# One decoder-trunk layer on one core: 512-column w_out and gate products, partial router logits, filler products in the tail, and a later fold for the sample rows

### What does this kernel compute?

```python
def _ple(h, p, g, w_gate, w_proj):
    gate = jax.nn.sigmoid((_rmsnorm(h, g) @ w_gate).astype(jnp.float32))
    return h + (gate * (p @ w_proj).astype(jnp.float32)).astype(h.dtype)

def _mixer(...):
    ...
    merged = jnp.sum(gates * yb.astype(jnp.float32), axis=0).astype(a.dtype)
    return merged @ w_out, conv_new, k_new, v_new

def _moe(x, w_router, b_router, w_up, b_up, w_down, b_down):
    logits = x.astype(jnp.float32) @ w_router.astype(jnp.float32) + b_router.astype(jnp.float32)
    top_v, top_i = lax.top_k(logits, TOP_K)
    gate = jax.nn.softmax(top_v, axis=-1)
    ...

# one layer: 512 prompt rows and 32 sample rows, D_MODEL 1024, 32 experts of width 1024, top 4
h = h + mixer(rmsnorm(h, g_mix))
h = h + moe(rmsnorm(h, g_ffn))
h = ple(h, p, g_ple, w_ple_gate, w_ple)
y = rmsnorm(h, g_final)
```

### What does the change do?

The chunks of w_out and of the gate weights become quarters of 512 rows by 512 columns, and each product of a prompt tile writes 512 columns instead of 256. In the w_out stage the first halves (rows 0 to 511 of w_out) of tiles 0 and 1 are worked before their second halves. Logits of a prompt tile are computed in two steps: eight products with the router weights as the stationary side, in four column groups with a partial sum each, a ScalarE copy, and one product with the fold matrix. The turns and logits are put at other places among the products. In the tail, 14 filler products of 512 columns stand ahead of the turn of the first normed rows; the fold of the sample rows' squares, and the standard deviation and reciprocal that use it, stand after tile 3's work instead of tile 2's. Some pairs of semaphores become one (not shown).

```diff
@@ -62,7 +62,8 @@
 PAIRS = 4
 BR_CHUNKS = 3 * PAIRS
 WO_CHUNKS = 4
-WO_COL = [0, 2, 1, 3]
+KH = KT // 2
+WO_OF = [[0, 1], [2, 3]]
 NM = Z_CHUNKS + BR_CHUNKS + WO_CHUNKS
 UPC, DNC = 8, 4
 BLK = UPC + DNC
...
@@ -82,6 +83,7 @@
 
 TB = tiles_after(Z_CHUNKS + BR_CHUNKS - 1) + NT
 ROUT = 8
+FILL = 14
 X_SLOT = [0, 1, 2, 2, 3]
 R0S = 5
 
...
@@ -972,7 +974,7 @@
             def m_copy(i):
                 act.wait_ge(mtr, i + 1)
                 if i >= 2:
-                    act.wait_ge(lg_mm, i - 1)
+                    act.wait_ge(lg_part, i - 1)
                 if i < NT - 1:
                     nc.scalar.activation(hTf[:, i % 2, :], slot2(2), ACT.Copy).then_inc(mtr_ev, 1)
                 else:
...
@@ -980,11 +982,20 @@
                                          slot2(2)[:, 0:KT * TS].rearrange("p (b j t) -> p b j t", b=2, t=TS), ACT.Copy)\
                       .then_inc(mtr_ev, 1)
 
+            def lg_copy(i):
+
+                act.wait_ge(lg_part, i + 1)
+                if i >= 2:
+                    act.wait_ge(lg_mm, i - 1)
+                nc.scalar.activation(lgp[:, i % 2, :], ps[:, 6 + i % 2, P:2 * P], ACT.Copy).then_inc(lgp_ev, 1)
+
             for i in range(NT):
                 moe_stat(i)
                 if i == 0:
                     p_high()
                 m_copy(i)
+                if i < NT - 1:
+                    lg_copy(i)
                 if i == 1:
                     act.wait_ge(ple_in, 16)
                     nc.scalar.activation(pl_h[:], raw[3][:], ACT.Copy).then_inc(pl_hi, 1)
...
@@ -1153,7 +1164,7 @@
                     in_square(i + 3)
                 if i == 0:
                     in_std(3)
-                if i == 2:
+                if i == 3:
                     in_std(4)
             out_std(4)
             act.wait_ge(o_done, 9)
...
@@ -1492,10 +1503,12 @@
 
             for i in range(NT):
                 if i < NT - 1:
-                    add_out(i)
+                    if i != 1:
+                        add_out(i)
                     m_rows(i)
                 if i == 0:
                     p_low()
+                    add_out(1)
                 if i == NT - 2:
                     add_out(i + 1)
                 if i == NT - 1:
...
@@ -2117,42 +2130,53 @@
                     pe.wait_ge(ms_done, KT)
                     for k in range(KT):
                         for part in (wo_h, wo_l):
-                            for g in range(WO_CHUNKS):
-                                j = WO_COL[g]
-                                w = part[g][:].bitcast(F32).rearrange("p (k n) -> p k n", k=KT)
-                                ins = mmul(ps[TS * j:TS * j + TS, 0, 0:QD], mS[:, k, :], w[:, k, :],
+                            for j in range(4):
+                                w = part[WO_OF[k // KH][j // 2]][:].bitcast(F32).rearrange("p (k n) -> p k n", k=KH)
+                                ins = mmul(ps[TS * j:TS * j + TS, 0, 0:QD], mS[:, k, :],
+                                           w[:, k % KH, QD * (j % 2):QD * (j % 2) + QD],
                                            start=(k == 0 and part is wo_h), stop=(k == KT - 1 and part is wo_l))
                         if k == 2:
                             h_turn(i - 1)
+                        if k == 5:
+                            part_logits(i - 1)
                     ins.then_inc(tiles_done, 1)
                     logits(i - 1)
                     return
-                order = [(g, k) for g in range(WO_CHUNKS) for k in range(KT)]
+                order = [(g, KH * (g // 2) + k) for g in range(WO_CHUNKS) for k in range(KH)]
                 if i == 0:
 
 
                     pe.wait_ge(mg_step, 3 * (KT - 2) + 2)
-                    order.sort(key=lambda gk: (gk[0] >= 2, max(gk[1] - KT + 3, 0) if gk[0] < 2 else gk[0]))
+                    order = order[:2 * KH] + [(g, KH + k) for k in range(KH) for g in (2, 3)]
                 seen = 0
-                for n, (g, k) in enumerate(order):
+                for n in steps:
+                    g, k = order[n]
                     if i == 0:
                         if k + 1 > seen:
                             pe.wait_ge(mg_l, k + 1)
                             seen = k + 1
-                        if k == 0:
+                        if k % KH == 0:
                             pe.wait_ge(split_done, Z_CHUNKS + BR_CHUNKS + g + 1)
-                    w_h = wo_h[g][:].rearrange("p (k n) -> p k n", k=KT)
-                    w_l = wo_l[g][:].rearrange("p (k n) -> p k n", k=KT)
-                    col = 256 * WO_COL[g]
-                    ins = three(slot2(i % 2)[0:r, col:col + 256], mTh[:, k, tok], mTl[:, k, tok],
-                                w_h[:, k, :], w_l[:, k, :], k == 0, k == KT - 1)
-                    if i == 1 and n == 4:
+                    w_h = wo_h[g][:].rearrange("p (k n) -> p k n", k=KH)
+                    w_l = wo_l[g][:].rearrange("p (k n) -> p k n", k=KH)
+                    ins = three(ps[0:r, 2 * (i % 2) + g % 2, :], mTh[:, k, tok], mTl[:, k, tok],
+                                w_h[:, k % KH, :], w_l[:, k % KH, :], k == 0, k == KT - 1)
+                    if i == 0 and n == KT - 1:
+                        out_rows(1, range(KT))
+                    if i == 1 and n == KT + 1:
                         p_turn()
-                    if i and n == 15:
+                    if i == 2 and n == 2:
+                        part_logits(0)
+                    if i == 2 and n == 5:
+                        logits(0)
+                    if i and n == (14 if i == 1 else 7):
                         h_turn(i - 1)
-                    if i and n == 23:
+                    if i > 1 and n == 11:
+                        part_logits(i - 1)
+                    if i > 1 and n == 14:
                         logits(i - 1)
-                ins.then_inc(tiles_done, 1)
+                if n == 2 * KT - 1:
+                    ins.then_inc(tiles_done, 1)
 
             def p_turn():
 
...
@@ -2181,13 +2205,27 @@
                     ins = mmul(out[TS * j:TS * j + TS], fold[:], part, start=True, stop=True)
                 ins.then_inc(folded, 1)
 
-            def logits(i):
+            def part_logits(i):
+
                 pe.wait_ge(mtr_ev, i + 1)
                 if i == 0:
                     pe.wait_ge(wr_done, 1)
                     pe.wait_ge(tl_done, NT + 1)
                 if i >= 2:
                     pe.wait_ge(r_step, R0S + ROUT * (i - 2) + 1)
+                for k in (0, 4):
+                    for j in range(4):
+                        ins = mmul(ps[NEXP * j:NEXP * j + NEXP, 6 + i % 2, P:2 * P], wr[:, k + j, :],
+                                   hTf[:, i % 2, P * (k + j):P * (k + j) + P], start=(k == 0), stop=(k == 4))
+                ins.then_inc(lg_part, 1)
+
+            def logits(i):
+                if i < NT - 1:
+                    pe.wait_ge(lgp_ev, i + 1)
+                    mmul(ps[:, 6 + i % 2, 0:NEXP], lgp[:, i % 2, :], fold[:], start=True, stop=True).then_inc(lg_mm, 1)
+                    return
+                pe.wait_ge(mtr_ev, i + 1)
+                pe.wait_ge(r_step, R0S + ROUT * (i - 2) + 1)
                 r = ROWS[i]
                 for k in range(KT):
                     ins = mmul(ps[0:r, 6 + i % 2, 0:NEXP], hTf[:, i % 2, r * k:r * k + r], wr[:, k, :],
...
@@ -2219,7 +2257,9 @@
                 if halves[-1] == 1:
                     ins.then_inc(pp_mm, 1)
 
-            for i in range(NT):
+            out_rows(0)
+            out_rows(1, range(KT, 2 * KT))
+            for i in range(2, NT):
                 out_rows(i)
             pe.wait_ge(pl_lo, 1)
             project_ple(0)
...
@@ -2416,9 +2456,10 @@
                     pe.wait_ge(g_sig, 2 * (i - 1))
                     for k in range(KT):
                         for part in (gate_h, gate_l):
-                            for g in range(4):
-                                w = part[g][:].bitcast(F32).rearrange("p (k n) -> p k n", k=KT)
-                                ins = mmul(ps[TS * g:TS * g + TS, 2 * GATE_SLOT[i], 0:QD], nS[:, k, :], w[:, k, :],
+                            for j in range(4):
+                                w = part[2 * (j // 2) + k // KH][:].bitcast(F32).rearrange("p (k n) -> p k n", k=KH)
+                                ins = mmul(ps[TS * j:TS * j + TS, 2 * GATE_SLOT[i], 0:QD], nS[:, k, :],
+                                           w[:, k % KH, QD * (j % 2):QD * (j % 2) + QD],
                                            start=(k == 0 and part is gate_h), stop=(k == KT - 1 and part is gate_l))
                     ins.then_inc(g_mm, 1)
                     return
...
@@ -2431,13 +2472,14 @@
                 for g in range(4):
                     if i == 0:
                         pe.wait_ge(split_done, NM + g + 1)
-                    w_h = gate_h[g][:].rearrange("p (k n) -> p k n", k=KT)
-                    w_l = gate_l[g][:].rearrange("p (k n) -> p k n", k=KT)
-                    for k in range(KT):
```

(60 more changed lines are left out.)

### What does the profiler show before the change?

The page is one execution under the profiler, slowest core; times in us unless marked ns, Lnnn a source line. Parts: engine busy times, 40 slices in busy tenths (PEclk is TensorE's granted clock), DMA queues, the critical chain, the costliest instruction groups (busy, mean ns, idle before and its releaser), DMA issues.

```text
span 1518.5 us, 38279 instructions
## 1 busy us (share of the span) xinstructions
PE 1485.4 (98%) x16304; PEld 848.4 (56%) x16304; DVE 732.7 (48%) x1619; ACT 242.9 (16%) x443; POOL 103.2 (7%) x136
## 2 busy tenths in 40 slices
PE   8999999999999999999999999999999999999897
PEld 7999999998543333443334433344433344333496
DVE  5468333353545433545334454345443354535684
ACT  5433322232200000000000000000000000001334
POOL 1000000000000000010000000000000001000050
PEclk9999999999999999999999999999999999999999
DMA  7511922352999999999999999999999999999741
GB/s 260 164 60 53 320 84 84 133 203 103 383 411 402 409 411 413 414 412 403 413 415 413 414 404 411 415 365 405 407 409 413 413 413 411 402 413 394 310 155 46
DMA packets 83618, 492.11 MB, mean 324 GB/s; under 512 B 13966, under 2 KB 19318, under 8 KB 30196
## 3 DMA queue, kind: packets, MB, share of 16 engines
q1 hardware_dynamic: 76404, 473.57, 78.5%
q0 software_dynamic: 7056, 17.56, 3.4%
q10 hardware_dynamic: 96, 0.07, 0.0%
HBM read 478.51 MB, written 29.79 MB: 335 GB/s over the span
## 4 chain that ended last, share of the span: by engine, by line
PE 86%; DVE 6%; DMA 3%; ACT 3%; SPq 1%; issue 1%; POOL 0%; POOLq 0%; DVEq 0%; ACTq 0%
PE ps L2265 43%; PE ps L2275 21%; PE ps L1915 10%; PE ps L2106 3%; PE ps L2262 2%; PE ps L1855 1%; PE ps L1856 1%; PE ps L1857 1%; DVE hq L1733 1%; ACT S L838 1%; DMA raw<-w_up 1%; DMA brow<-b_down 1%; DMA yk<-y_rows 1%; DVE S L1226 1%; PE ps L2123 0%
## 5 line engine op out<-in xcount | busy, mean ns | idle before, releaser
L2265 PE MATMUL ps<-raw,xT 128*32 128x512 f32 x6072 | 658.3, 593 | 0.7 <-DMA raw<-w_up 0.7
L2265 PEld LDWEIGHTS ps<-raw,xT 128*32 128x32 f32 x6072 | 194.1, 110 | 447.9 <-issue 446.3
L2275 PE MATMUL ps<-raw,acT 128*32 128x256 f32 x6144 | 337.4, 379 | 0.0
L2275 PEld LDWEIGHTS ps<-raw,acT 128*32 128x32 f32 x6144 | 199.6, 110 | 144.9 <-issue 18.5
L1628 DVE TENSOR_SCALAR gl<-ps 128x256 f32<-128x256 f32 x96 | 34.8, 418 | 446.3 <-ACT gl L1011 446.3
L1661 DVE STREAM_TRANSPOSE acT<-arow 32x192 f32<-32x192 f32 x512 | 189.3, 370 | 7.4
L1652 DVE STREAM_TRANSPOSE xT<-xg 32x256 f32<-32x256 f32 x372 | 161.8, 435 | 13.6 <-DMA xg<-m_rows,ius 8.0
L1011 ACT ACTIVATE gl<-ps 128x256 f32<-128x256 f32 x96 | 29.9, 385 | 657.7 <-PE ps L2265 657.7
L1915 PE MATMUL ps<-aTh,wh 128*128 128x272 f32 x512 | 107.3, 291 | 1.5 <-DVE qTl L1319 1.0
L1915 PE MATMUL ps<-aTh,wl 128*128 128x272 f32 x512 | 106.0, 288 | 0.0
L1915 PE MATMUL ps<-aTl,wh 128*128 128x272 f32 x512 | 105.6, 288 | 0.0
(11 more groups left out here) (385 smaller groups left out, 1288.0 us busy)
## 6 DMA issues: line engine op xcount, KB each, us to landing
raw<-w_up SPq DMA_DIRECT2D x253, 1024.0 KB, 11.6
raw<-w_down_rows SPq DMA_DIRECT2D x128, 1024.0 KB, 17.1
raw<-w_mix SPq DMA_DIRECT2D x25, 1024.0 KB, 5.0
y_rows<-c_zero SPq DMA_DIRECT2D x4, 2176.0 KB, 21.0
yk<-y_rows SPq DMA_DIRECT2D x8, 1024.0 KB, 9.1
raw<-w_ple_chunks SPq DMA_DIRECT2D x4, 1024.0 KB, 12.4
ahead<-w_up SPq DMA_DIRECT2D x3, 1024.0 KB, 15.2
xin<-x_prompt SPq DMA_DIRECT2D x4, 512.0 KB, 6.3
```

The source lines that it names most:

```text
L2265: ins = mmul(ps[32 * j:32 * j + 32, b, :], xT[:, k, 32 * g:32 * g + 32], w[:, 512 * q:512 * q + 512], start=False, stop=(k == UPC - 1))
L2275: ins = mmul(ps[32 * j:32 * j + 32, bank + b, 0:LB], a, raw[slot][:, D * (k % 2) + LB * q:D * (k % 2) + LB * q + LB], start=(k == 0), stop ...
```

### How fast was the old version?

| | before |
|---|---|
| time, median of 3 runs | 1516.87 us (1516.74 to 1518.71) |
| profiled execution, its own time | 1520.39 us |
| span of the profiled execution | 1518.5 us |
| mean granted TensorE clock | 0.994 |
| TensorE busy | 1485.4 us (98%) |
| VectorE / ScalarE / GpSimd busy | 732.7 / 242.9 / 103.2 us |

### What was predicted before the run?

The prediction took TensorE to bound all three stages. Wide products 1, logits and gaps 2.5, moved fold 3.1 and filler 0.5 us sum to 7.1 us less: 1509.8 us, range 1505.5 to 1514.

### What happened to the run time?

The kernel now needs 0.56% less time.

| | before | changed |
|---|---|---|
| time, median | 1516.87 us (1514.11 to 1518.71, 5 runs) | 1508.53 us (1507.07 to 1508.78, 5 runs) |
| ratio to before, 95% interval | | 0.9944, 0.9932 to 0.9955 |
| span of the profiled execution | 1518.5 us | 1506.6 us |

The kernel is 8.3 us faster by the medians, 8.5 us by the ratio (6.8 to 10.3 us). The two spans differ by 11.9 us, more than that, because the profiled execution of before (1520.39 us) lay 3.5 us above its median. A second timing of the changed kernel, on another chip, gave 1510.32 us (1506.41 to 1512.53, 6 runs) and 0.9949 (0.9931 to 0.9967).

A forecast was written before the change was run, and what follows sets the result against it.

The forecast's parts named there:

- Logits: w_out stage: a tile's logits, 1.71 us before, take 0.6 us less for each of four tiles, 2.4 us.
- The discount for what stands behind w_out: Behind w_out's last tile: the routing chain may not move up by all of 3.2 us, so 2.5 us are kept.
- Width: w_out and gate products: wide products bring 0 to 1 us for each of the two stages, 1 us in all.
- Gaps in w_out: w_out stage: halves of two tiles worked in turn give time for splits and transfers, 0.8 us.
- The moved fold: Tail: takes away the 1.65 us wait and about 1.5 us of half clock behind it, 3.1 us.
- the room on ScalarE: Tail: ScalarE has room for the later square root while TensorE does the sample's gate products; no size given.
- The filler: Tail: keeps TensorE warm before the first turn and hastens that turn by some 0.5 us.
- Its other effect: Tail: the gate products that the filler speeds up run into a wait for VectorE anyway; no size given.

### Why was the prediction right, and which of its steps were not?

The forecast was 1509.8 us, 7.1 us less than before, and the kernel took 1508.53 us, 8.3 us less. The main cause of the outcome is that TensorE, which sets the pace, has less to do and waits less in two stages: cheaper router logits (3.5 us, 3.0 us net), wide products in w_out and the gates (2.1 us measured with part of the tiles narrow again, 2.7 us by estimate for all), and the fold moved out of a gap (2.2 us net). Against the kernel before with only the fold moved, the changed one is 4.2 us shorter from the first w_out product to the turn of the first expert's rows (81.35 instead of 85.53 us, with the 1.1 us given back there already taken off) and 1.3 us shorter from the turn of tile 2 to the sample rows' gate products. With the 2.2 us of the fold that makes 7.7 us in stretches that repeat, inside the interval of the measured gain, 6.8 to 10.3 us. The filler's 0.46 us would come on top if it reaches the end. That the sum of the forecast came within 1.2 us of the measured gain is in part luck, as its errors had both signs.

- **Logits: right in kind, too small in size.** The forecast had 0.6 us less for each of four tiles, 2.4 us, of which, with 0.8 us of gaps, 2.5 us were kept. With the old logits put back into the changed kernel, w_out took 2.34 us more for three tiles and 1.12 us more for the fourth, 3.46 us in all. The term that was mis-sized is the partial products: 0.9 us by the pace of the sample rows' 256-column products, but they move 128 columns and took 0.57 us, and 0.44 us among the sample rows' products.
- **The discount for what stands behind w_out: right in kind, somewhat small.** The forecast gave up 0.7 of 3.2 us because the routing chain might not move up by all of it. The changed kernel waits 1.0 to 1.2 us for the gather of the first expert's rows, and the stretch from the sample rows' logits to the turn of these rows is 1.1 to 1.4 us longer than before. With the old logits put back, TensorE arrived later and that wait was 0.5 us.
- **Width: mis-sized.** The forecast counted 0 to 1 us for each stage and 1 us for both, because two narrow products 0.12 us apart and a wide one of 0.24 us look the same. The means at full clock are 0.120 and 0.227 us in the gates: 0.013 us for each pair, which over the 48 pairs of a tile makes 0.6 us. With narrow products put back into two tiles of w_out and three of the gates, w_out took 0.57 us more in both traces of it and a gate tile 14.02 instead of 13.42 us. For four tiles of w_out and the two and a half gate tiles that run at full clock with no wait this is about 4 x 0.29 + 2.5 x 0.6 = 2.7 us, an estimate, since the first two tiles of w_out were not tried narrow. Timed beside the changed kernel, the kernel with five narrow tiles was 3.4 us slower (4.4 us by the ratios), somewhat more than the 2.4 us read from its traces, of which 0.3 us is extended to half a tile by the same pace; that remainder stays open.
- **Gaps in w_out: this step failed, at little cost.** The 0.8 us wait for an input transfer was counted as removable. The kernel before with only the fold moved has the same w_out code and had no such wait (55.92 instead of 56.67 us): it was a matter of the one execution. What both executions of the old w_out code have is a wait of 0.3 us for a split of the weights, and the changed kernel has none. Of the 4.17 us between that kernel's 55.92 us and the changed one's 51.75 us, logits make 2.34 us, width 1.15 us by the estimate above and this wait 0.3 us; 0.4 us stay open, as the new places of the turns and the merged semaphores were not tried alone. The half-and-half order is worth far more than 0.8 us, but against the new layout in plain order and not against the old kernel: tile by tile the stage took 3.75 us more, with waits of 1.2 and 0.5 us for the split quarters and half clock (0.50 granted from 318 to 320 us) behind them.
- **The moved fold: the wait and the clock right, the room on ScalarE wrong.** The forecast was 3.1 us. Moved alone in the kernel before, it shortened the stretch between the turns of tiles 3 and 4 from 17.58 to 14.01 us, 3.57 us, so the wait of 1.65 us and the 3.4 us at half clock behind it were real and cost a little more than forecast. But the forecast also said that ScalarE had room for the later square root while TensorE did the sample rows' gate products. It had time for the square root, not for bringing the sigmoid table back: that load, 1.28 us, started only when the products had ended, and the last stretch grew by 1.26 us. The net is 2.2 us by the trace, and 1.8 us by the times (between 3.8 us faster and 0.2 us slower). With one small sigmoid ahead of the wait the stretch from the sample rows' first gate product to the end fell from 16.12 to 15.06 us. The Trainium skill, "ScalarE: Activation LUTs", section "What ACT_TABLE_LOAD costs", gives 1283 ns for the load itself and 2.66 us with the drain; the trace agrees with the first, 1.28 us, and shows the sigmoid starting 0.02 us after the load has ended, so here the added time was half of the page's total.
- **The filler: right as far as it was measured.** Forecast 0.5 us, measured 0.46 us from the first turn to the first gate product, with a granted clock of 1.00 instead of 0.50 there. Its other effect was said to run into a wait for VectorE, and no further gain is to be seen: without the filler the kernel took 1509.14 us, ratio 0.9940 against 0.9944. So the times don't show that even the 0.46 us reach the end.

The errors pulled both ways: width and logits were set too low by about 2.8 us together, the gaps, the fold and what the routing keeps of the gain too high by about 1.9 us.

### What carries over to other kernels?

A function moved on ScalarE moves its table loads too: look at which function stands next behind it, and whether its load waits behind a semaphore; a small activation of the same function ahead of the wait takes the load off the chain. Rows rounded to 0.01 us hide what a product costs when hundreds follow each other; take the distance of two landmarks that enclose a full stretch and divide. And compare two executions of one code before a gap of under 1 us is counted as something to win.

### What did the runs show of the hardware that was not expected?

VectorE's sum of two 1024-column rows in SBUF takes 1.23 us if it starts ahead of a GpSimd sum of the same kind, and up to 3.4 us if it starts behind one. The two engines take turns: the one that comes second waits, and the one that is ahead does not. In the tail of the kernel before, the chain of waits with VectorE's two sums for tile 1, and then GpSimd's timeline:

```profile
1445.63 3.35 DVE hq L1733
...
1449.08 1.24 DVE hq L1733
```

```profile
1441.10 6.79 POOL L750 TENSOR_TENSOR yk<-yk 128x1024 f32<-128x1024 f32 x2 [20.43 <-DMA yk<-y_rows]
1449.11 6.71 POOL L750 TENSOR_TENSOR yk<-yk 128x1024 f32<-128x1024 f32 x2 [1.22 <-DMA yk<-y_rows]
```

The same two sums and GpSimd's timeline in the kernel with w_out tile by tile:

```profile
1441.85 6.91 DVE L1746 TENSOR_TENSOR hq<-hq,yk 128x1024 f32<-128x1024 f32 x2
```

```profile
1437.37 6.80 POOL L752 TENSOR_TENSOR yk<-yk 128x1024 f32<-128x1024 f32 x2 [19.36 <-DMA yk<-y_rows]
1445.34 5.63 POOL L752 TENSOR_TENSOR yk<-yk 128x1024 f32<-128x1024 f32 x2 [1.17 <-DMA yk<-y_rows]
```

In the first, VectorE's second sum started 0.03 us ahead of GpSimd's second pair and took its 1.24 us while that pair was already under way; the pair took 6.71 us. In the second, GpSimd's pair started 0.02 us ahead of VectorE's second sum (1445.36 us); the pair took 5.63 us, both of VectorE's sums took 6.91 us together instead of 4.74 us in the changed kernel, and the turn of tile 1 came 17.1 us after that of tile 0 instead of 15.0 us. In each of the ten traces VectorE's first sum for tile 1 started while one of GpSimd's ran and ended 1.08 to 1.09 us after that one had ended. GpSimd was ahead at the second sum in three of the ten traces, and the turn of tile 1 came 15.9, 17.1 and 17.2 us after that of tile 0, against 14.6 to 15.3 us in the others. That the order changes between executions of one kernel, and is a source of the spread of some microseconds in the times, is likely but not shown. The Trainium skill, "GPSIMD Engine Reference", section "Specifications", has the two engines share SBUF interfaces, with contention where VectorE reads two SBUF inputs, as these sums do; the trace agrees.
